# Second mixer: where ScalarE's copies of pooled and transposed tiles stand beside the weight splits of the second run of gates

### What does this kernel compute?

```
def second_mixer(h):
    proj = h @ w_in                                   # branch inputs, then 4 x 1024 gate columns
    y_mla  = mla(...)                                 # latent attention
    y_sg   = gelu(u) * (causal(w_s) @ layernorm(gelu(v)) + b_s)     # spatial gating
    y_conv = bg * short_conv(cg * xin)                # 3 taps
    y_pool = ((windowed mean - p) @ w_pool) * scale   # 4 windows
    gates  = sigmoid(gl + gate_b)                     # 4 x 1024
    merged = sum_b gates[b] * (y_b @ w_br[b])
    return merged @ w_out
```

### Which lines change?

On ScalarE, the splits of the first two slabs of `gate2b` move from ahead of the four copies to behind them. No instruction is added or taken away, and the other engines' programs stay as they are.

```diff
             gates("gate2a", 2 * DT, False)
-            split_first_act(act, "gate2b")
             for i in range(2):
                 act.wait_ge(pool_psum, i + 1)
                 nc.scalar.activation(arena[:, bOUT + 6 + i, :], aux[:, 2 + i, :], ACT.Copy,
                                      scale=pcol("pool_scale2", i)).then_inc(pool_out, 1)
             for i in range(2):
                 act.wait_ge(sgt_psum, i + 1)
                 nc.scalar.activation(arena[:, bOUT + i, :], aux[:, i, :], ACT.Copy).then_inc(sgt_ready, 1)
+            split_first_act(act, "gate2b")
             gates("gate2b", 0, True)
```

### What did one profiled run look like?

How to read it: one execution, slowest core, us unless ns; L and a number is a source line. 1 busy time by engine, 2 the same in 40 slices (tenths; PEclk the granted TensorE clock), 3 DMA queues, 4 the chain that set the end, 5 groups by cost and what they waited for, 6 DMA issues and landing times.

```text
span 3376.0 us, 62851 instructions
## 1 busy us (share of the span) xinstructions
PE 3202.6 (95%) x25640; PEld 2430.3 (72%) x25640; DVE 1578.3 (47%) x2342; ACT 1133.1 (34%) x1623; POOL 1203.3 (36%) x612
## 2 busy tenths in 40 slices
PE   7999999979899999999988999989998999999999
PEld 5757888848688887777766856458886774448887
DVE  6755553194255545677130421444152576636060
ACT  5413443212433333443233313232222334632221
POOL 3323444424144412444433422024443264314443
PEclk9999999989899999999999999999999899999999
DMA  3212333313000001555332322113332121023333
GB/s 135 81 38 82 99 94 100 106 55 95 12 3 3 3 24 60 193 183 179 123 98 73 95 68 62 50 61 95 100 94 81 50 71 36 1 62 94 100 93 100
DMA packets 73073, 266.37 MB, mean 79 GB/s; under 512 B 8207, under 2 KB 8218, under 8 KB 72704
## 3 DMA queue, kind: packets, MB, share of 16 engines
q1 hardware_dynamic: 72000, 260.32, 24.3%
q0 software_dynamic: 896, 3.52, 0.3%
HBM read 261.71 MB, written 2.10 MB: 78 GB/s over the span
## 4 chain that ended last, share of the span: by engine, by line
PE 75%; issue 10%; DVE 7%; POOL 4%; ACT 3%; DMA 0%; POOLq 0%; DVEq 0%; SPq 0%; ACTq 0%
PE gp L388 53%; POOL w_low L357 4%; PE gp L1227 4%; PE gp L2174 2%; PE gp L314 2%; PE gp L2678 2%; PE aux L1353 1%; PE aux L1227 1%; PE gp L1985 1%; PE gp L2637 1%; PE gp L2655 1%; PE aux L1994 1%; PE aux L565 1%; DVE arena L1667 1%; DVE aux L2858 1%
## 5 line engine op out<-in xcount | busy, mean ns | idle before, releaser
L357 POOL TENSOR_TENSOR w_low<-ring,w_high 128x1024 fp32r<-128x1024 f32 x397 | 955.9, 2408 | 1755.8 <-ACT w_high L326 1755.8
L326 ACT ACTIVATE w_high<-ring 128x1024 fp32r<-128x1024 f32 x397 | 420.1, 1059 | 1345.1 <-PE gp L388 1287.6
L388 PE MATMUL gp<-ffn_h,w_high 128*128 128x512 f32 x2432 | 757.4, 393 | 12.7 <-DVE ffn_h L418 5.1
L388 PEld LDWEIGHTS gp<-ffn_h,w_high 128*128 128x128 f32 x2432 | 455.1, 189 | 123.7 <-POOL w_low L357 12.5
L388 PE MATMUL gp<-ffn_h,w_low 128*128 128x512 f32 x1216 | 474.9, 391 | 0.0
L388 PE MATMUL gp<-ffn_high,w_high 128*128 128x512 f32 x928 | 361.9, 390 | 3.3 <-POOL w_low L357 3.2
L388 PE MATMUL gp<-ffn_high,w_low 128*128 128x512 f32 x864 | 336.9, 390 | 0.0
L388 PE MATMUL gp<-ffn_low,w_high 128*128 128x512 f32 x864 | 336.7, 390 | 0.0
L388 PEld LDWEIGHTS gp<-ffn_h,w_low 128*128 128x128 f32 x1216 | 229.1, 188 | 48.0
L2102 DVE TENSOR_TENSOR arena<-arena 128x512 f32<-128x512 f32 x64 | 152.9, 2389 | 200.3 <-ACTq L163 200.3
L388 PE MATMUL gp<-in_h,w_high 128*128 128x512 f32 x768 | 239.6, 393 | 4.7 <-DVE in_h L416 4.7
(11 more groups left out here) (470 smaller groups left out, 5166.6 us busy)
## 6 DMA issues: line engine op xcount, KB each, us to landing
ring<-in_weights SPq DMA_DIRECT2D x437, 512.0 KB, 3.6
H<-in_ada SPq DMA_DIRECT2D x48, 512.0 KB, 4.3
X<-in_x SPq DMA_DIRECT2D x4, 512.0 KB, 7.5
out_x<-X SPq DMA_DIRECT2D x8, 256.0 KB, 4.8
arena<-in_sm POOLq DMA_DIRECT2D x1, 1024.0 KB, 5.0
cst<-in_cst SPq DMA_DIRECT2D x1, 756.0 KB, 9.9
arena<-in_hy_f_w POOLq DMA_DIRECT2D x1, 512.0 KB, 4.5
arena<-in_hy_delta POOLq DMA_DIRECT2D x1, 512.0 KB, 6.4
```

The lines of the kernel that those rows point to most:

```text
L326: nc.scalar.activation(w_high[:, slab % PARTS, :], ring[:, slab % RING, :], ACT.Copy).then_inc(high_ready, 1)
L357: nc.gpsimd.tensor_tensor(w_low[:, slab % PARTS, :], ring[:, slab % RING, :], w_high[:, slab % PARTS, :], ALU.subtract).then_inc(low_ready, 1)
L388: last = nc.tensor.matmul(gp[:, t.bank, :], wt[:, slab % PARTS, w], x(k), start=(k == 0 and q == 0), stop=(k == sum(kt) - 1 and q == 2))
```

### What were the times without the change?

| | us |
|---|---|
| median of 3 runs | 3378.77 (3377.24 to 3387.88) |
| the profiled execution's own time | 3377.85 |
| its span in the trace | 3376.0 |
| TensorE matmul busy | 3202.6 (95%) |
| VectorE busy | 1578.3 (47%) |
| GpSimd busy | 1203.3 (36%) |
| ScalarE busy | 1133.1 (34%) |
| mean granted clock of TensorE | 0.975 |

### Faster or slower?

Run time stayed within half a per cent, down by 0.24%.

| | before | after |
|---|---|---|
| median of 12 runs each, us | 3387.47 (3377.24 to 3394.04) | 3378.27 (3372.07 to 3384.21) |
| ratio | | 0.9976, 95% interval 0.9966 to 0.9986 |
| span of the profiled execution, us | 3376.0 | 3378.3 |
| its mean granted clock of TensorE | 0.975 | 0.972 |

The ratio is worth 8.1 us (4.7 to 11.5) of 3387.47; the two medians lie 9.2 us apart, inside that interval. The kernel is faster by 0.24%, which is less than the executions of one kernel scatter: the twelve of the kernel before span 16.8 us. The two profiled executions alone would say the opposite, 2.3 us slower; why they do is part of what follows.

A forecast was written before the change was run, and what follows sets the result against it. The prediction took TensorE to set the pace in the changed stretch. It summed 6.51 us of idle time and 1.90 us of pooling branch to 8.41 us: 3378.77 - 8.41 = 3370.4 us, between 3366.0 and 3374.5.

The forecast's parts named there:

- The predicted saving of all the idle time, 6.51 us: Between convolution and pooling branches: TensorE's 6.51 us wait for the pooled copies goes in full once the copies run early.
- The predicted 1.90 us: Pooling branch: without idle time ahead, its 15.65 us at clock 0.89 returns to 13.75 us at 1.00, saving 1.90 us.
- the level from which the sum was taken: Whole kernel before the change: 3378.77 us, from which the forecast subtracted the 8.41 us saving.
- The strongest way to the other side: In the 87.26 us of gates: the granted clock falls there instead; at 0.89 throughout, 10.8 us more, time 3381.2 us.

### Why was the prediction right about the gain and wrong about the time?

**Main cause of the measured outcome.** TensorE's pause between the convolution branch and the pooling branch is gone. With the splits first, ScalarE waited for a weight slab that could be loaded only after the convolution branch, and the pooled copies stood behind that wait: 6.50, 7.05 and 6.81 us of idle time in three profiles with the splits ahead of the pooled copies, 0 in three with the pooled copies first. With only the pooled copies moved ahead the kernel took 0.9979 of the time before (0.9967 to 0.9992), with only the transposed ones 1.0004 (0.9991 to 1.0017); the full change 0.9976 (0.9966 to 0.9986).

**The predicted saving of all the idle time, 6.51 us: right.** The two branches are one unbroken piece of 27.47 us in all three profiles without the pause.

**The predicted 1.90 us, from a pooling branch at full clock once the pause ahead of it is gone: right in kind, at the low end in size.** The pooling branch fell from 15.65 us at a mean granted clock of 0.89 to 13.73 at 1.00. Other executions with the pause had it at 16.68 (0.84) and 16.97 us (0.82), so the term is 1.9 to 3.2 us. With the order of before and 6.00 us of useless products in the pause the clock stayed at 1.00 and the branch took 14.00 us: the clock that fell in the pause was the cause, not VectorE or the PSUM banks. 1.00 is the 2.4 GHz level of the engine and 0.5 the 1.2 GHz one; a figure between is a mean over both. In the kernel before the trace reads 1.00 up to 1959.0 us, 0.53 to 1962.6, 0.50 in the pooling branch up to 1966.0 and 1.00 from there. The pause as a whole, by the windows view:

```profile
1956.20:1962.65 6.45, 0.00 (x1) 0.01 (x1) 0.67 (x1) 3.32 (x5) 2.49 (x2) 0.73 0.48 164
```

The Trainium skill, TensorE: Matmul & The Clock Gate, Part 1, names the lower rate as that of an idle engine; the three pauses of 6.45 to 7.05 us without a matmul, at a mean granted clock of 0.66 to 0.73, agree.

**The step that failed: the level from which the sum was taken, and with it the range.** The prediction was 3378.77 - 8.41 = 3370.4 us, with a range of 3366.0 to 3374.5; the measured median is 3378.27. The first three runs of the kernel before had a median of 3378.77, twelve had 3387.47. The level taken was thus 8.7 us too low, more than the whole miss of 7.9 us: 3387.47 - 8.41 = 3379.06 is 0.8 us from the measured median. Another 25 runs (median 3385.66) and another ten (3387.17) of the unaltered kernel lie at the higher level too. The three runs had a spread of 10.6 us in plain sight (3377.24 to 3387.88), wider than the whole range given. The level goes with how much of its time TensorE runs at the lower clock: in 25 runs of the unaltered kernel, those at a mean granted clock of 0.974 or more had a median of 3380.87 us, those at 0.970 or less 3389.74 us. The profiled execution that the rows came from stood at 0.975, as high as the best of those 25. Whether the first three runs were low by chance, and what lets the clock fall more often in one execution than in another, stays open.

**The two profiles side by side mislead for the same reason.** By their spans the changed kernel is 2.3 us slower. It came to the convolution branch, which lies ahead of all that the removed pause touches, at 1949.13 us, the kernel before at 1942.40; but the kernel before, profiled a second time, came to it at 1950.31. Only the stretch that the change touches can be compared.

**The strongest way to the other side: it came true in part.** The prediction named the granted clock falling behind the removed pause, in the gates, as the way to lose the gain, and put it at nothing in its sum. In two of the three profiles with the pooled copies first the clock did fall right behind the branches, to means of 0.75 and 0.62 in the spatial-gating products, with TensorE busy all through. In none of the five profiles with the pooled copies behind the splits did these products take more than 8.06 us. Two of those five had useless products in the pause, and in one of them, with 12.01 us of such products, TensorE had no pause there either. The page of the Trainium skill named above lists the lower rate as that of an idle engine; here TensorE ran matmuls in 12.50 of 12.50 us, and the measurement decides. From the start of the convolution branch to the end of the gates:

| profile | idle | pooling branch | spatial gating | gates | in all, us |
|---|---|---|---|---|---|
| before | 6.50 | 15.65 | 8.06 | 87.26 | 131.22 |
| before, again | 7.05 | 16.68 | 8.06 | 87.29 | 132.83 |
| transposed copies ahead | 6.81 | 16.97 | 8.06 | 87.28 | 132.87 |
| after | 0 | 13.73 | 8.06 | 87.26 | 122.79 |
| after, again | 0 | 13.73 | 10.44 | 88.04 | 125.95 |
| pooled copies ahead | 0 | 13.73 | 12.50 | 89.19 | 129.16 |

The means are 132.31 and 125.97 us: 6.3 us of gain over these six, of the 9.5 that the two branches give on the average (35.90, 37.48 and 37.53 us with the pause, 27.47 without); 3.2 us are given back behind them on the average. The 8.4 us of the first pair of profiles is thus the sum of a pause at the cheap end and nothing given back. The timed gain of 8.1 us (4.7 to 11.5) agrees with both figures; that it came so close to the predicted 8.41 us is in part luck, as two terms that the sum did not hold, a dearer pause and a clock that falls behind it, work against each other. Whether the removed pause is what lets the clock fall there, or chance, three profiles against five do not settle, and the profile with the pause filled whole speaks against the missing pause alone.

### What carries over to other kernels?

An engine that works through its program in order holds up, at a wait, all that stands behind it, here the pooled copies for a slab that they did not need: look for a wait whose end depends on the very engine that waits for what follows, and put first what is ready. Read the gain from the stretch, in stage times that both traces share, and not from spans of two executions. For a predicted time, first ask how far the executions of the unaltered kernel scatter; here 16.8 us between the fastest and the slowest of twelve runs stood against a gain of about eight.

### What did the runs show of the hardware that was not expected?

- The granted clock fell to 0.62 (mean of 12.50 us) and 0.75 (mean of 10.44 us) in the spatial-gating products, small products with weights of 1 x 64 and 128 x 64, with no idle time of TensorE ahead of them in the trace: two profiles of three with the pooled copies first, none of five with them behind the splits.
- Once the splits ran beside the pooling branch, a VectorE addition with both inputs in the SBUF (line 2396) took 2.59 us under GpSimd's subtraction, where it took 0.69 in the kernel before, and a second one took 1.77 us. VectorE's busy time in the pooling branch went from 9.69 us to 11.17, with fewer instructions (12 for 14). The multiplication that has one input in PSUM kept its 0.69 us. The Trainium skill, SBUF — State Buffer, "Who interferes with whom", says that a VectorE instruction with two SBUF inputs contends with a GpSimd instruction that reads the SBUF; the trace agrees. It cost no time here, as TensorE stayed busy for the branch's whole 13.73 us.
